# Branch products of the gate stage from high and low parts, branches as the outer loop

## The diff under test

The branch products become triples of F32R products like those of the gates. For this, each branch of `OT` is split into `oh` and `ol` and each block of `w_branch` into `bh` and `bl`. To hold only one split branch at a time, the order of blocks is turned round: the branch `n` is the outer loop and the column block `j` the inner one. To make room, the constants and gains that only early stages use are freed with those stages, the gate weights `gate`, `c3` and `om` move into `TT`, and the ring of value pages moves from `TT` into the parts of `OT` that hold branches 0 and 1, so its first transfers wait until these are split (`olow_ready`). `FIRST_V` goes from 22 to 23.

```diff
-        cst = sb("cst", [128, c_early])
+        c_keep = consts_at["gm_mid"][0]
+        cst = sb("cst", [128, c_keep])
...
+        cst_first = sb1("cst_first", [128, c_early - c_keep])
+        qn_gain = sb1("qn_gain", [128, 640])
...
-            load(cst[:, :], C_d[:, 0:c_early], head_in)
+            load(cst[:, :], C_d[:, 0:c_keep], head_in)
+            load(cst_first[:, :], C_d[:, c_keep:c_early], head_in)
...
-        wgate = [sb3(f"gate{n}", [128, KD, 128]) for n in range(2)]
-        c3 = sb3("c3", [128, 640])
-        om = sb3("om", [128, 256])
+        oh, ol = split_part("branch_high", [128, 2, NCOL]), split_part("branch_low", [128, 2, NCOL])
+        bh = [split_part(f"out_high{n}", [128, 2, 128]) for n in range(2)]
+        bl = [split_part(f"out_low{n}", [128, 2, 128]) for n in range(2)]
...
-        vring = [flatT[:, 3072 + 1024 * n:4096 + 1024 * n] for n in range(3)]
+        flatO0 = OT[:, 0:2, :].rearrange("p a b -> p (a b)")
+        flatO1 = OT[:, 2:4, :].rearrange("p a b -> p (a b)")
+        vring = [flatO0[:, 1024 * n:1024 * n + 1024] for n in range(2)] + [flatO1[:, 0:1024]]
+        c3, om = flatT[:, 3072:3712], flatT[:, 3712:3968]
+        wgate = [flatT[:, 4096 + 1024 * n:5120 + 1024 * n].rearrange("p (k n) -> p k n", k=KD) for n in range(2)]
...
-        FIRST_V = 22
+        FIRST_V = 23
...
             def load(w):
-                j, n = w // 4, w % 4
+                n, j = w // KD, w % KD
...
                 sy.wait_ge(wlow_ready, 4 * KD - 1 + a)
+                sy.wait_ge(blow_ready, 4 * KD - 1 + a)
...
             def values(g):
+                if g in (0, 2):
+                    pool.wait_ge(olow_ready, 3 if g == 0 else 6)
                 if g >= 3:
                     pool.wait_ge(vA_used, g - 2)
...
                 w, c = u // 3, u % 3
-                n = w % 4
+                n, j = w // KD, w % KD
...
+                if c == 0:
+                    pe.wait_ge(blow_ready, w + 1)
+                if j == 0:
+                    pe.wait_ge(olow_ready, 3 * n + c + 1)
                 for a in range(2):
-                    last = MM(U, wbr[w % 2][:, a, :], OT[:, 2 * n + a, cols], start=(a == 0), stop=(a == 1))
+                    MM(U, bh[w % 2][:, a, :], oh[:, a, cols], start=(a == 0), stop=False)
+                    MM(U, bh[w % 2][:, a, :], ol[:, a, cols], start=False, stop=False)
+                    last = MM(U, bl[w % 2][:, a, :], oh[:, a, cols], start=False, stop=(a == 1))
...
                 nc.scalar.copy(whigh[w % 2][:, :, :], wgate[w % 2][:, :, :]).then_inc(whigh_ready, 1)
+                nc.scalar.copy(bh[w % 2][:, :, :], wbr[w % 2]).then_inc(bhigh_ready, 1)
+
+            def branch_high(n, c):
+                cols = slice(c * TC, c * TC + TC)
+                nc.scalar.copy(oh[:, :, cols], OT[:, 2 * n:2 * n + 2, cols]).then_inc(ohigh_ready, 1)
...
                 nc.scalar.copy(hTh[:, k0:k1, cols], hT[:, k0:k1, cols]).then_inc(xhigh_ready, 1)
+                if n:
+                    branch_high(0, n - 1)
...
                 A(sgm[u % 2], bank(u % 3)[:, 0:TC], ACT.Sigmoid).then_inc(sg_ready, 1)
+                if w % KD == KD - 1 and w // KD < 3:
+                    branch_high(w // KD + 1, c)
...
                 V.tensor_tensor(wlow[w % 2][:, :, :], wgate[w % 2][:, :, :], f32(whigh[w % 2][:, :, :]), ALU.subtract).then_inc(wlow_ready, 1)
+                dve.wait_ge(bhigh_ready, w + 1)
+                V.tensor_tensor(bl[w % 2][:, :, :], wbr[w % 2], f32(bh[w % 2][:, :, :]), ALU.subtract).then_inc(blow_ready, 1)
+
+            def branch_low(n, c):
+                cols = slice(c * TC, c * TC + TC)
+                dve.wait_ge(ohigh_ready, 3 * n + c + 1)
+                V.tensor_tensor(ol[:, :, cols], OT[:, 2 * n:2 * n + 2, cols], f32(oh[:, :, cols]), ALU.subtract).then_inc(olow_ready, 1)
...
+                if n:
+                    branch_low(0, n - 1)
...
-                j, n = w // 4, w % 4
+                n, j = w // KD, w % KD
...
+                if j == KD - 1 and n < 3:
+                    branch_low(n + 1, c)
```

More of the change, by code:

```diff
@@ L88, in shape_constants @@
     c["ones"] = np.ones((128, 128))
+    c["negtri"] = -1.0 * (a >= b)
     c["gm_mid"] = -(1.0 * (a <= b) * same - 1.0 * (a <= mid) * same) / 16.0
@@ L96, in shape_constants @@
     c["eye88"] = 1.0 * np.broadcast_to((np.arange(64) // 8) == (np.arange(64) % 8), (128, 64))
-    c["negtri"] = -1.0 * (a >= b)
     c["causalneg"] = NEG * (a >= b)
@@ L209, in build @@
         c_early, c_late = consts_at["negones"][0], consts_at["onehot8"][0]
-        cst = sb("cst", [128, c_early])
+        c_keep = consts_at["gm_mid"][0]
+        cst = sb("cst", [128, c_keep])
         def K(name, r=128):
             a, w = consts_at[name]
-            return cst[0:r, a:a + w] if a < c_early else late[0:r, a - c_early:a - c_early + w]
+            if a < c_keep:
+                return cst[0:r, a:a + w]
+            return cst_first[0:r, a - c_keep:a - c_keep + w] if a < c_early else late[0:r, a - c_early:a - c_early + w]
         eps = sb("eps", [128, 1])
@@ L218, in build @@
         g_mix, g_ffn, g_mem = sb("g_mix", [128, KD]), sb("g_ffn", [128, KD]), sb("g_mem", [128, KD])
[L219 to L228, removed]
         TT = sb("TT", [128, 8, SEQ])
@@ L241, in sb1 @@
             return first_stages.enter_context(nc.sbuf_tensor(name, shape, F32))
+        cst_first = sb1("cst_first", [128, c_early - c_keep])
+        qn_gain = sb1("qn_gain", [128, 640])
+        kn_mem = sb1("kn_mem", [128, 64])
+        kn_cmp = sb1("kn_cmp", [128, 64])
+        g_gla = sb1("g_gla", [128, 64])
+        pe_kv = sb1("pe_kv", [64, 2, 64])
+        phi_kv = sb1("phi_kv", [64, 2, 64])
+        pe_mean = sb1("pe_mean", [64, 2])
+        gate_up = sb1("gate_up", [16, 128])
+        gate_b = sb1("gate_b", [1, 128])
+        tab = sb1("tab", [33, 4])
         VA = sb1("VA", [128, NT, 256])
@@ L661, in _ @@
             chain(V.memset(one[:, :], 1.0))
-            dve.wait_ge(head_in, 80)
+            dve.wait_ge(head_in, 96)
             V.memset(Sa[:, :], 0.0).then_inc(const_ready, 1)
@@ L1957, in build @@
         wlow = [split_part(f"gate_low{n}", [128, KD, 128]) for n in range(2)]
-        wgate = [sb3(f"gate{n}", [128, KD, 128]) for n in range(2)]
-        c3 = sb3("c3", [128, 640])
-        strict3, restart3, blk128 = c3[:, 0:128], c3[:, 128:384], c3[:, 384:640]
-        om = sb3("om", [128, 256])
+        oh, ol = split_part("branch_high", [128, 2, NCOL]), split_part("branch_low", [128, 2, NCOL])
+        bh = [split_part(f"out_high{n}", [128, 2, 128]) for n in range(2)]
+        bl = [split_part(f"out_low{n}", [128, 2, 128]) for n in range(2)]
         wout = TT[:, :, :]
@@ L1965, in build @@
         kring = [flatT[:, 1024 * n:1024 * n + 1024] for n in range(3)]
-        vring = [flatT[:, 3072 + 1024 * n:4096 + 1024 * n] for n in range(3)]
+        flatO0 = OT[:, 0:2, :].rearrange("p a b -> p (a b)")
[3 more added lines that the diff above has]
+        wgate = [flatT[:, 4096 + 1024 * n:5120 + 1024 * n].rearrange("p (k n) -> p k n", k=KD) for n in range(2)]
         zAs = [flatT[:, 6144 + 256 * n:6400 + 256 * n] for n in range(2)]
+        strict3, restart3, blk128 = c3[:, 0:128], c3[:, 128:384], c3[:, 384:640]
         aAs = [flatT[:, 6656 + 256 * n:6912 + 256 * n] for n in range(2)]
@@ L1986, in build @@
         (gu_done, sg_ready, mrg_done, mtmp_ready, xhigh_ready, xlow_ready, whigh_ready, wlow_ready, c3_in, kA_used, vA_used, z_ready,
-         lab_ready, suf_ready, X_done, w_ready, aA_ready, om_ready, oT_done, oaT_ready, w0_in, U0_done, ps_zero, wout0_in, chV3, chA3) = (
+         lab_ready, suf_ready, X_done, w_ready, aA_ready, om_ready, oT_done, oaT_ready, w0_in, U0_done, ps_zero, wout0_in, chV3, chA3,
+         ohigh_ready, olow_ready, bhigh_ready, blow_ready) = (
             sem("gates_" + n) for n in ("gu_done", "sg_ready", "mrg_done", "mtmp_ready", "xhigh_ready", "xlow_ready", "whigh_ready", "wlow_ready",
                              "c3_in", "kA_used", "vA_used", "z_ready", "lab_ready", "suf_ready", "X_done", "w_ready", "aA_ready", "om_ready",
-                             "oT_done", "oaT_ready", "w0_in", "U0_done", "ps_zero", "wout0_in", "chV3", "chA3"))
+                             "oT_done", "oaT_ready", "w0_in", "U0_done", "ps_zero", "wout0_in", "chV3", "chA3",
+                             "ohigh_ready", "olow_ready", "bhigh_ready", "blow_ready"))
         f32 = lambda v: v.bitcast(F32)
@@ L2157, in _ @@
                     act.wait_ge(mrg_done, u - 1)
-                if w % 4 == 0 and c == 2:
-                    A(sg0s[:, w // 4, :], bank(u % 3)[:, S0:TC], ACT.Sigmoid)
+                if w < KD and c == 2:
+                    A(sg0s[:, w, :], bank(u % 3)[:, S0:TC], ACT.Sigmoid)
                 A(sgm[u % 2], bank(u % 3)[:, 0:TC], ACT.Sigmoid).then_inc(sg_ready, 1)
+                if w % KD == KD - 1 and w // KD < 3:
+                    branch_high(w // KD + 1, c)
```

## The computation

```python
o = jnp.stack([o_a, o_b, o_c, o_m], axis=2)            # (rows, 4, 256)
u = jnp.einsum('blnc,ncd->blnd', o, lp['w_branch'])     # (rows, 4, 1024)
gates = jax.nn.sigmoid(bi['gM'].reshape(b, l, N_BRANCH, D_MODEL))   # gM = rmsnorm(x) @ w_in[..., merge columns]
x = x + jnp.sum(gates * u, axis=2) @ lp['w_out']
return x + hmoe(rmsnorm(x, lp['norm_ffn_g']), lp)
```

## Baseline

| | before |
|---|---|
| median of 3 (lowest to highest) | 2100.86 us (2094.48 to 2104.38) |
| the profiled execution, its span | 2094.12 us, 2092.2 us |
| mean granted clock of TensorE over the span | 0.93 |
| TensorE matmul busy over the span | 1825.6 us (87%) |
| TensorE weight load, VectorE, ScalarE, GpSimd busy | 1163.2, 891.9, 538.4, 521.5 us |
| gate products, lines 2112, 2113, 2114 (768 each) | 261.2, 247.6, 247.5 us busy |
| branch products, line 2118 (384 records) | 126.5 us busy, 452 ns each, from 983 to 1527 us |
| value products, line 2084 (512) | 39.6 us busy |

### One profiled run, no edit

The page is one execution under the profiler, slowest core; times in us unless marked ns, Lnnn a source line. Parts: engine busy times, 40 slices in busy tenths (PEclk is TensorE's granted clock), DMA queues, the critical chain, the costliest instruction groups (busy, mean ns, idle before and its releaser), DMA issues. The chain is left out here.

```text
span 2092.2 us, 25632 instructions
## 1 busy us (share of the span) xinstructions
PE 1825.6 (87%) x9698; PEld 1163.2 (56%) x9698; DVE 891.9 (43%) x1522; ACT 538.4 (26%) x1153; POOL 521.5 (25%) x618
## 2 busy tenths in 40 slices
PE   5899999996999999675999999999999956899991
PEld 2345555554666788334988787878854423334440
DVE  2454443332567766583775656552211141111114
ACT  2122222322567555352121212121110000111110
POOL 0746730000300000210123323311000005555643
PEclk9899999997789999888999999999999977999995
DMA  8433310000200000764456656553421108777777
GB/s 298 147 99 103 108 58 28 28 18 13 72 1 1 1 1 1 255 229 154 138 161 216 205 196 196 176 167 108 136 91 58 61 12 333 271 273 248 229 253 263
DMA packets 149193, 282.55 MB, mean 135 GB/s; under 512 B 37271, under 2 KB 101440, under 8 KB 139561
## 3 DMA queue, kind: packets, MB, share of 16 engines
q0 software_dynamic: 52576, 182.06, 24.7%
q1 hardware_dynamic: 96522, 99.19, 15.1%
HBM read 341.56 MB, written 32.92 MB: 179 GB/s over the span
## 5 line engine op out<-in xcount | busy, mean ns | idle before, releaser
L2112 PE MATMUL PS<-rows_high,gate_high 128*128 128x344 f32 x768 | 261.2, 340 | 16.5 <-DVE rows_low L2234 16.5
L890 PE MATMUL PS<-arena,OT 128*128 128x492 f32 x560 | 254.8, 600 | 7.5 <-ACT small L562 7.5
L2113 PE MATMUL PS<-rows_low,gate_high 128*128 128x344 f32 x768 | 247.6, 322 | 0.0
L2114 PE MATMUL PS<-rows_high,gate_low 128*128 128x344 f32 x768 | 247.5, 322 | 0.0
L890 PEld LDWEIGHTS PS<-arena,OT 128*128 128x128 f32 x560 | 106.3, 197 | 119.7 <-issue 107.2
L2112 PEld LDWEIGHTS PS<-rows_high,gate_high 128*128 128x128 f32 x768 | 146.8, 191 | 46.2 <-issue 39.5
L2113 PEld LDWEIGHTS PS<-rows_low,gate_high 128*128 128x128 f32 x768 | 146.4, 191 | 2.0
L2114 PEld LDWEIGHTS PS<-rows_high,gate_low 128*128 128x128 f32 x768 | 146.5, 191 | 0.0
L2053 POOL DMA_INDIRECT TT<-in_cache_sb_k,page_rows x64 | 61.3, 958 | 318.0 <-DVE TT L2205 270.4
L2160 ACT ACTIVATE small<-PS 128x344 f32<-128x344 f32 x96 | 43.8, 457 | 346.2 <-PE PS L2118 346.1
L2118 PE MATMUL PS<-OT,small 128*128 128x344 f32 x384 | 126.5, 452 | 0.0
(11 more groups left out here) (543 smaller groups left out, 3081.8 us busy)
## 6 DMA issues: line engine op xcount, KB each, us to landing
gate<-in_w_in SPq DMA_DIRECT2D x32, 512.0 KB
item_rows<-small SPq DMA_DIRECT2D x48, 256.0 KB
arena<-in_w_in SPq DMA_DIRECT2D x5, 1722.0 KB, 13.8
OT<-in_x_prompt SPq DMA_DIRECT2D x8, 512.0 KB
hT_scratch<-OT SPq DMA_DIRECT2D x8, 512.0 KB
small<-in_w_branch SPq DMA_DIRECT2D x32, 128.0 KB
arena_last<-in_x_prompt SPq DMA_DIRECT2D x8, 512.0 KB
normed_rows<-arena_last SPq DMA_DIRECT2D x8, 512.0 KB
```

The costliest lines, as they stand in the source:

```text
L890: last = MM(bank(PBANK[c])[0:R, 0:CH], hTs[:, j, 0:R], W1(j, c * CH, CH), start=(j == 0), stop=(j == KD - 1))
L2112: MM(G, H[:, k, :], hTh[:, k, cols], start=(k == 0), stop=False)
L2113: MM(G, H[:, k, :], hTl[:, k, cols], start=False, stop=False)
L2114: MM(G, L[:, k, :], hTh[:, k, cols], start=False, stop=(k == KD - 1))
```

## Measured

Faster: a run takes 0.77% less time than it did.

The changed kernel took 2079.26 us (median of 14 runs, 2069.54 to 2092.55), the kernel before 2096.87 us on the same chip (14 runs, 2091.84 to 2104.38). The ratio is 0.9923 with a 95% interval of [0.9901, 0.9945]: faster by about 16 us by the ratio (17.6 by the medians), not by 39.

The account below looks back on a forecast made before the run. The prediction took TensorE to set the pace in the gate stage. It summed its terms, -42 + 4, to about -39 us and forecast 2062 us, with a range of 2050 to 2080 us.

Parts of the forecast that it names:

- That TensorE sets the pace of the stage: Gate stage, 96 units, about 983 to 1530 us: TensorE busy for all 100.00 us from 1200 to 1300, VectorE for 57.25.
- The products: Gate stage: branch products fall from 1.25 to 0.95 us a unit, 29 us; about 25 units without cached values save 2 to 3 more.
- That `FIRST_V` 23 (value products and column sums one unit later) takes away the 11.7 us of waits for column sums: Units 39, 57, 75: column sums one unit later come after VectorE's weight subtraction, 10 to 12 us gained.
- The extra work on ScalarE and VectorE: Added casts and subtractions: about 0.3 us a block, 0.85 us per branch piece, off TensorE's path except at the start.
- The start-up: Start of the gate stage: the only part of the added casts and subtractions on TensorE's path, 1 to 2 us.
- The hold of the third value page: Third value page waits until unit 23 has split branch 1, with key pages behind it: 0 to 4 us added.
- The rival: Gate stage: VectorE merges late, holding TensorE 1.75 us in each of 32 blocks, 56 us back, 2115 us; chance of slower 0.03.
- the terms -42 and +4: Whole-kernel sum of the forecast: -42 us of gains and +4 us of added cost, given as about -39 us.

## Review

### Why the prediction was wrong

**The main cause of the result.** The change won about 20 us with its cheaper branch products and nothing with its new schedule (value products from unit 23 on and not 22), which I had counted at 10 to 12 us. With two F32 products put back in place of the six F32R ones the kernel took 2098.54 us, 19.3 us more than the changed one. TensorE still loses 15.7 us in the stage to waits for column sums and value pages, and runs at a lower clock after them, because the weights of the next block land late. With that load released as soon as the block two before is split, the waits fell to 3.0 us and the kernel took 2053.81 us. The lateness was there before the change: in the gate stage of the kernel before ScalarE waited 43.7 us for weights and VectorE 46.4 us for ScalarE.

The 2079.26 us lie inside the range of 2050 to 2080 us, just below its upper end, but that was luck: the gain fell 21 us short, and the time stayed inside because the kernel before took 2096.87 us in 14 runs, 4 us less than the 2100.86 from which I had subtracted.

**That TensorE sets the pace of the stage: right.** Fewer cycles on it came out as time, unit by unit.

**The products, 0.30 us a unit and 0.10 us more without values, 31 us in all: mis-sized.** The six products run at the pitch that I forecast (0.16 us), but the saving is 0.20 to 0.21 us in both kinds of unit, 20 us. I took the 1.25 us from the first F32 branch product to the first value product as the products' own cost. Part of that is the handover to the value products, which remains: the last F32R product is followed by a value product after 0.24 us and not 0.16. In units without values I did not look at a single one: there the F32 products hold TensorE for 0.89 us (1045.06 to 1045.95), and the gate product behind them takes 0.42 us to the next start, 0.26 more than the pitch: 1.15 us against 0.95. The two errors add up to 11 us. The Trainium skill, "FP8 and Floating Point Precision", section "TensorE Precision Notes", gives a true FP32 product four passes; as an estimate from that and the F32R pitch of 0.157 us, two products would cost 8 x 0.157 = 1.26 us and the saving would be 0.31 us. The units without values show 1.15 us, and the measurement decides.

**That `FIRST_V` 23 (value products and column sums one unit later) takes away the 11.7 us of waits for column sums: the step that failed.** I saw that three column sums stood in the units in which VectorE subtracts the weights, and moved them past it in thought. I did not ask why VectorE was so late there, nor what else TensorE needs from it in the neighbouring units. The row in which VectorE waited 18.4 us for ScalarE between 1200 and 1300 us lay before me; I used it to price the work, and not to find the late load behind it. With `FIRST_V` 23 alone the kernel before took 2093.61 us, the same as with 22 (ratio 1.0011, 0.9987 to 1.0036), with 13.1 us of waits. The waits for the subtraction itself did go; the new ones are for masked sums one unit behind a hand-off of weights (6.8 us, units 31, 49 and 67) and for value pages (6.3 us, in units 39 and 57 again). VectorE can stay late for three units: in the changed kernel, after a weight block that came 3.79 us late and the logarithm step behind it, it was still 4.3 us late with unit 38 (sigmoid ready at 1189.66, merge at 1193.96 us). A consumer moved by one unit meets the lag elsewhere, as a masked sum that isn't ready or as a value page whose gather stands behind a key page in GpSimd's queue. With `FIRST_V` 24 the changed kernel had 15.8 us of such waits, all for values.

**The extra work on ScalarE and VectorE: small, as forecast, with one term not shown.** VectorE is busy for 309 us of 539 in the stage. The start-up (1 to 2 us) can't be put down to the splits: units 1 and 2 took 9.13 and 6.38 us in the changed kernel, but 9.18 and 6.32 us in the kernel before with only `FIRST_V` changed, which splits nothing more, and 7.42 and 4.83 us with the early weight load. The hold of the third value page cost GpSimd 5.3 us of waiting and TensorE nothing: units 24 and 25 took the usual 5.46 and 5.47 us, so the 0 to 4 us set aside for it were not needed.

**The rival: named in the right place, but at the wrong size.** I priced a VectorE that is late enough to hold TensorE at 1.75 us in every block, 56 us. It does hold TensorE, but only in a few units, and it already did so in the kernel before (its 11.7 us).

The account of the 10.7 us by which the stage got shorter, worked out from the starts of its units: 19.5 us saved by the products (95 units lie ahead of the end point, at 0.20 to 0.21 us), 3.7 us given back in units 0 to 2, and 5.0 us more in waits and low clock in the units behind. Against the usual time of a unit of their kind the units from 3 on took 17.8 us more in the kernel before, 22.8 in the changed kernel, and 3.1 with the early weight load. Forecast were 31 us saved by products, 10 to 12 by waits and up to 6 given back (the terms -42 and +4 make -38, not -39, which changes nothing). What is not settled is how the 3.7 and 5.0 us vary from run to run; only one execution of each kernel was traced, and the times of the changed kernel spread over 23 us where those of the kernel before spread over 13.

### What to carry to other kernels

A wait that a consumer has in certain units is not removed by moving the consumer until it is known why the producer is late; follow the lag back to its first wait, here a load that was asked for only one unit ahead of its use. When a change takes a reader away from a buffer (here TensorE no longer reads the branch weights as they land), look at what releases the next load: the old, late release may now be needless, and here it was worth 25 us, more than the change itself. Read the cost of a product from the period of a whole unit, in each kind of unit, not from the distance between two starts of different types.

### What the runs showed of the hardware

In units without value products two F32 products of 128x128 by 128x344 held TensorE for 1.15 us, the slow start behind them included, and six F32R products of the same shape for 0.95 us (a pitch of 0.157 us), so the split into three products takes only 17% less time. A product that follows one of the other type starts later: from an F32R product to a narrow F32 value product it is 0.24 us. The first F32R product behind F32 ones takes longer to the next start, 0.26 us behind the value products and 0.42 us behind the wide F32 products. An idle time of 5.75 us was followed by about 4.5 us of gate products 0.29 us apart and not 0.16 (granted clock 0.50, the 1.2 GHz level), which cost 2.0 us in the next unit on top of the wait itself.
